# A fused two-block network: order of work around the last recurrent block, at the head groups' starts and in the last head group

## The edit

Seven things are changed, all in the order of work; what is computed stays the same.

- The last recurrent block has a function of its own on ScalarE. Its four gate sigmoids wait for block 14's b instead of its y, have a semaphore step each, and a dummy sigmoid stands ahead of them. TensorE's first chunk waits for each bank by itself. The splits of y (`y_hi`, `y_lo`) are laid in pieces between the steps of the block's chain, with VectorE now splitting weight units 2 and 3 in place of GpSimd.
- Gate rows 0 to 5 are made between units 4 to 7 of the first `lru_out` chunk, rows 6 and 7 behind it; the second chunk waits for each of its banks by itself.
- At the head groups' starts ScalarE makes the first exponentials ahead of the third and fourth head's query and key copies, and the silu of the gate chunk behind the second step's work of the next group.
- VectorE splits unit 35 of a group after the first combination of the next group.
- In the last group VectorE combines step s + 1 after output s - 1, and the splits stand between the maxima and that output; ScalarE's splits stand ahead of the exponentials.
- Ten instead of twelve output units are laid between the last group's steps, and the other two behind its last product with v.
- The last four gate rows are made within and right behind the last group's steps, ahead of the normalization; a dummy square root stands ahead of them on ScalarE.

```diff
--- before.py
+++ after.py
@@ -287,7 +287,7 @@
 
 def shared_lo(name, u):
 
-    return name == "lru_out" and u < 4 or u % 2 == 1 and (name == "lru_out" and u >= 32 or name == "att_in" and u < 16)
+    return name == "lru_out" and u < 2 or u % 2 == 1 and (name == "lru_out" and u >= 32 or name == "att_in" and u < 16)
 
 
 SPLIT_BEFORE = []
@@ -302,6 +302,9 @@
     _made[_pool] += 1
 SPLIT_UNITS = [U for U, by in enumerate(LO_BY) if by is not None]
 AHEAD = 5
+
+
+ROWS_BEFORE = {4: (0, 1), 6: (2, 3), 7: (4, 5)}
 
 
...
@@ -590,7 +594,7 @@
         OUT_UNITS = ([(c, u) for c in range(2) for u in range(OUT_AHEAD)] + [(c, u) for c in range(2) for u in range(OUT_AHEAD, 8)]
                      + [(c, u) for c in range(2, 4) for u in range(8)])
         OUT_DONE = [max(j for j, unit in enumerate(OUT_UNITS) if unit[0] == c) + 1 for c in range(4)]
-        OUT_FILL = ((0,), (1, 2), (3,), (4, 5), (6,), (7, 8), (9,), (10, 11))
+        OUT_FILL = ((0, 1), (2,), (3,), (4,), (5,), (6,), (7,), (8, 9))
         block = ctx.enter_context(nc.Block())
 
         def landed(U, i=None, per=0):
@@ -1141,13 +1145,18 @@
                     pe.wait_ge(s_ylo, k + 1)
                 return ft(k, m)
             all_tiles = lambda c: [(m, 4 * ((c + 1) % 2) + m) for m in range(4)]
-            pe.wait_ge(s_sg, KT + 1)
-            product("lru_out", 0, KT, CHUNK, all_tiles(0), lru_y)
-            pe.wait_ge(s_gs, KT + 2)
-            for j in range(8):
-                gate_row(j, j % 4, j - 3 if j >= 4 else 0)
-            pe.wait_ge(s_gbe, 8)
-            product("lru_out", 1, KT, CHUNK, all_tiles(1), ft)
+            for u in range(8):
+                for j in ROWS_BEFORE.get(u, ()):
+                    if j == 0:
+                        pe.wait_ge(s_gs, KT + 2)
+                    gate_row(j, j % 4, j - 3 if j >= 4 else 0)
+                multiply(UNIT0["lru_out"] + u, 2 * u, 2, KT, CHUNK, all_tiles(0), lru_y,
+                         hold={m: (s_ri, m + 1) for m in range(4)} if u == 0 else None)
+            for j in range(6, 8):
+                gate_row(j, j % 4, j - 3)
+            for u in range(8):
+                multiply(UNIT0["lru_out"] + 8 + u, 2 * u, 2, KT, CHUNK, all_tiles(1), ft,
+                         hold={m: (s_gbe, 5 + m) for m in range(4)} if u == 0 else None)
             pe.wait_ge(s_re, RES0["lru_out"] + 1)
             product("lru_out", 2, KT, CHUNK, all_tiles(2), ft)
 
@@ -1302,21 +1311,27 @@
                 multiply(UNIT0["att_out"] + j, 2 * u, 2, KT, CHUNK, [(m, 2 * ((c + 1) % 2) + m) for m in range(TT)], att_y,
                          tile_done=s_gd if j == len(OUT_UNITS) - 1 else None)
             last = GROUPS - 1
-            pe.wait_ge(s_e2, 4 * GROUPS)
             for s in range(8):
                 if s < 7:
                     scores(last, s + 1)
                 if s:
                     weights_values(last, s - 1)
                 for n, j in enumerate(OUT_FILL[s]):
+                    if j == 0:
+                        pe.wait_ge(s_e2, 4 * GROUPS)
                     if j == OUT_AHEAD:
                         pe.wait_ge(s_dqe, 4 * GROUPS)
                     out_unit(j)
                     if n == 0:
                         weights_transposes(last, s)
+                        if s == 7:
+                            gate_row(8, 4, 0)
+                            gate_row(9, 5, 0)
             weights_values(last, 7)
-            for j in range(8, 12):
-                gate_row(j, 4 + j % 2, j - 1 if j >= 10 else 0)
+            gate_row(10, 4, 9)
+            gate_row(11, 5, 10)
+            for j in range(OUT_FILL[7][-1] + 1, 2 * OUT_AHEAD):
+                out_unit(j)
             pe.wait_ge(s_oe, 8 * GROUPS)
             for q in range(2):
                 pe.wait_ge(s_oy, GROUPS + q)
@@ -1616,9 +1631,6 @@
             def lru_block(b, ahead, i=None):
 
                 n = lambda plus: b + plus if i is None else i * 2 + (b + plus)
-                if ahead is None:
-                    act.wait_ge(s_wused, UNIT0["lru_out"])
-                    y_hi(0, 4, FTH, YL)
                 act.wait_ge(s_gt, n(1))
                 act.wait_ge(s_y, n(2))
                 for j in range(4):
@@ -1630,33 +1642,58 @@
                 for d in range(2):
                     ins = act.activation(LW[:, d, :], RI[:, 2 * d, :], ACT.Tanh, scale=BV[:, b % 2, 9 + d:10 + d])
                 ins.then_inc(s_ab, 1)
-                if ahead is not None:
-                    hi(ahead, UNIT, i, 8)
+                early = 1 if i is not None else 2
+                for u in range(early):
+                    hi(ahead + u, UNIT, i, 8)
                 act.wait_ge(s_w2, n(1))
                 act.activation(LWF, LWF, ACT.Sqrt, scale=-1.0).then_inc(s_sqr, 1)
-                if ahead is not None:
-                    for u in range(1, 4):
-                        hi(ahead + u, UNIT, i, 8)
+                for u in range(early, 4):
+                    hi(ahead + u, UNIT, i, 8)
+
+            def last_lru_block():
+
+                act.activation(SC[:, 438:439], ident[:, 0:1], ACT.Sigmoid)
+                act.wait_ge(s_wused, UNIT0["lru_out"])
+                y_hi(0, 2, FTH, YL)
+                act.wait_ge(s_gt, KT)
+                act.wait_ge(s_b, KT - 1)
+                for j in range(4):
+                    act.activation(RI[:, j, :], PS[:, 4 + j, :], ACT.Sigmoid, bias=BV[:, 1, 5 + j:6 + j]).then_inc(s_ri, 1)
+                act.wait_ge(s_y, KT + 1)
+                act.activation(SG, PS[:, 3, :], ACT.Sigmoid).then_inc(s_sg, 1)
+                y_hi(2, 6, FTH, YL)
+                act.wait_ge(s_sg, KT + 1)
+                for d in range(2):
+                    act.activation(LA[:, d, :], RI[:, 2 * d, :], ACT.Exp, scale=BV[:, 1, 9 + d:10 + d])
+                for d in range(2):
+                    ins = act.activation(LW[:, d, :], RI[:, 2 * d, :], ACT.Tanh, scale=BV[:, 1, 9 + d:10 + d])
+                ins.then_inc(s_ab, 1)
+                his("lru_out", [4])
+                y_hi(8, 4, FTH, YL)
+                act.wait_ge(s_w2, KT)
+                act.activation(LWF, LWF, ACT.Sqrt, scale=-1.0).then_inc(s_sqr, 1)
+                his("lru_out", [5])
+                y_hi(12, KT - 13, FTH, YL)
 
             with act.Fori(0, KT // 2 - 1) as i:
                 for b in range(2):
                     lru_block(b, UNIT0["lru_in"] + 8 + 4 * b, i)
             lru_block(KT - 2, UNIT0["lru_out"])
-            lru_block(KT - 1, None)
+            last_lru_block()
 
             def gate_rows_out(dest, j, bank):
 
                 act.wait_ge(s_gb, j + 1)
                 act.copy(dest[:, j % 4 * CHUNK:(j % 4 + 1) * CHUNK], PS[:, bank, :]).then_inc(s_gbe, 1)
 
-            y_hi(4, KT - 5, FTH, YL)
-            his("lru_out", range(4, 6))
+            his("lru_out", range(6, 8))
             act.wait_ge(s_y, KT + 2)
             y_hi(KT - 1, 1, FTH, YL)
             act.dma_start(CX, t["ctx_2"].rearrange("b (t p) d -> p (b t) d", p=P)).then_inc(s_cx2, 16)
-            his("lru_out", range(6, 12))
             for j in range(8):
                 gate_rows_out(G_LAT if j < 4 else G_CTX, j, j % 4)
+                if j % 2:
+                    his("lru_out", {1: (8, 9), 3: (10,), 5: (11,), 7: ()}[j])
             his("lru_out", range(12, 16))
 
             def lru_squares(c):
@@ -1695,7 +1732,7 @@
 
             def take_chunk(i, part, dest, tiles, bank, silu=False):
 
-                act.wait_ge(s_wused, i * 32 + (UNIT0["att_in"] + 32 + 8 * part + 8))
+                act.wait_ge(s_wused, i * 32 + (UNIT0["att_in"] + (0 if silu else 32) + 8 * part + 8))
                 for m in range(tiles):
                     ins = act.activation(dest[:, m, :], PS[:, bank + m, :], ACT.Silu) if silu else act.copy(dest[:, m, :], PS[:, bank + m, :])
                 ins.then_inc(s_dqe, 1)
@@ -1745,14 +1782,16 @@
                         y_hi(2 * (u - 28), 2, DYH, DYT)
                 if tail:
                     act.wait_ge(s_dye, GROUPS - 1)
-                for j in range(4):
+                for j in range(2):
                     att_hi(i, [32 + j])
-                    if tail and j < 2:
+                    if tail:
                         y_hi(8 + 2 * j, 2, DYH, DYT)
                     qk_out(i, j)
-                    if j == 2:
-                        exponentials(i, 0, 1)
-                take_chunk(i, 3, RG, 2, 0, silu=True)
+                exponentials(i, 0, 1)
+                qk_out(i, 2)
+                att_hi(i, [34])
+                qk_out(i, 3)
+                att_hi(i, [35])
 
             att_hi(-1, range(5, 10))
             for u, behind in ROWS_IN_KEYS.items():
@@ -1770,6 +1809,8 @@
                     att_hi(i, [2 * s + 4])
                     weights_out(i, s)
                     att_hi(i, [2 * s + 5])
+                    if s == 1:
+                        take_chunk(i, 3, RG, 2, 0, silu=True)
                     if s == 3:
```

(77 more changed lines are left out.)

## What the kernel has to compute

```python
def rglru_mixer(h_lat, h_ctx, w_in, conv_w, conv_b, gate_w, gate_b, lam, w_out, need_ctx_out):
    u_lat, g_lat = jnp.split(h_lat @ w_in, 2, axis=-1)
    ...
    xc_lat = dwconv(u_lat, conv_w, conv_b)        # likewise for the context
    # per direction d: r, i = sigmoid(xc @ gate_w[d] + gate_b[d]); log_a = -8 r softplus(-lam[d])
    #   a = exp(log_a); b = sqrt(-expm1(2 log_a)) * (i * xc); h = scan(a * h + b)
    ...
    y_lat = ((outs_lat[0] + outs_lat[1]).astype(h_lat.dtype) * jax.nn.silu(g_lat)) @ w_out
    y_ctx = ...                                   # the same with w_out

def diff_attend(q, k, v, lam):
    s = jnp.einsum("bhcqd,bhckd->bhcqk", q, k).astype(jnp.float32)
    p = jax.nn.softmax(s, axis=-1)
    attn = p[:, :, 0] - lam * p[:, :, 1]
    return jnp.einsum("bhqk,bhkv->bhqv", attn.astype(v.dtype), v)

# attention layer: q, k, v, g = split(h @ w_in); q and k normalized and rotated;
# y = (rms_norm(o, subln_g) * (1 - lam_init) * silu(g)) @ w_out
# after each layer: x = x + gate * y
```

## The kernel as it stood

| | before |
|---|---|
| median of 3 runs | 2581.56 us (2578.78 to 2582.4) |
| profiled execution | 2581.66 us, span 2579.9 us |
| TensorE matmul busy | 2506.0 us, 97% of the span |
| VectorE, ScalarE, GpSimd busy | 56%, 46%, 10% |
| mean granted TensorE clock | 0.991 |
| DMA | mean 166 GB/s |
| chain that ended last | TensorE 89%, ScalarE 4%, VectorE 4%, issue 2%, DMA 1% |

### One profiled run, no edit

One profiled execution on the slowest core, in us unless ns is written; L12 is line 12 of the kernel. 1 busy time (PEld: TensorE's weight loads), 2 busy tenths in 40 slices (PEclk: granted clock), 3 DMA queues, 4 the chain that ended last, 5 costly groups with the idle time before them and its releaser, 6 DMA issues.

```text
span 2579.9 us, 31491 instructions
## 1 busy us (share of the span) xinstructions
PE 2506.0 (97%) x12080; PEld 1957.0 (76%) x12080; DVE 1445.9 (56%) x1903; ACT 1180.1 (46%) x1739; POOL 270.9 (10%) x142
## 2 busy tenths in 40 slices
PE   6999999999999999999999999899999999999979
PEld 5887777777777666788877777688887877878757
DVE  4644445555545545466777676644745375654754
ACT  6444334553444434456655555424525344252542
POOL 0000000000000000002555554200300000000000
PEclk9999999999999999999999999999999999999999
DMA  6567777736788788875333333324434243342324
GB/s 219 179 188 262 242 237 254 245 107 218 240 266 268 271 281 283 280 241 164 91 94 96 92 92 90 107 81 139 146 94 138 82 122 101 94 131 87 117 90 131
DMA packets 277314, 429.42 MB, mean 166 GB/s; under 512 B 14518, under 2 KB 93132, under 8 KB 276044
## 3 DMA queue, kind: packets, MB, share of 16 engines
q1 hardware_dynamic: 275788, 422.28, 51.8%
q10 hardware_dynamic: 1408, 5.51, 0.5%
HBM read 425.64 MB, written 2.10 MB: 166 GB/s over the span
## 4 chain that ended last, share of the span: by engine, by line
PE 89%; ACT 4%; DVE 4%; issue 2%; DMA 1%; SPq 0%; ACTq 0%; DVEq 0%
PE ps L733 63%; PE ps L1114 11%; PE ps L806 3%; PE ps L1097 2%; ACT ring_hi L1348 1%; PE ps L884 1%; PE ps L911 1%; PE ps L1238 1%; PE ps L1220 1%; PE ps L784 1%; PE ps L1069 1%; PE ps L817 1%; DMA ring<-in_od_w_in 1%; DVE ring_lo L1820 1%; PE ps L896 1%
## 5 line engine op out<-in xcount | busy, mean ns | idle before, releaser
L1348 ACT CAST ring_hi<-ring 128x1024 fp32r<-128x1024 f32 (+2 forms) x598 | 619.4, 1038 | 1039.6 <-PE ps L733 598.2
L1820 DVE TENSOR_TENSOR ring_lo<-ring,ring_hi 128x1024 fp32r<-128x1024 f32 (+2 forms) x518 | 624.7, 1212 | 782.4 <-ACT ring_hi L1348 779.6
L733 PE MATMUL ps<-ring_hi,act_hi 128*128 128x512 f32 (+2 forms) x1272 | 513.7, 404 | 10.1 <-issue 4.4
L733 PE MATMUL ps<-ring_hi,act_lo 128*128 128x512 f32 (+2 forms) x1272 | 493.3, 388 | 0.0
L733 PE MATMUL ps<-ring_lo,act_hi 128*128 128x512 f32 (+2 forms) x1272 | 491.9, 387 | 0.0
L733 PE MATMUL ps<-ring_hi,features_hi 128*128 128x512 f32 x1152 | 460.2, 399 | 11.6 <-ACT second_block L1626 8.0
L733 PE MATMUL ps<-ring_hi,features_lo 128*128 128x512 f32 x1152 | 451.3, 392 | 0.0
L733 PE MATMUL ps<-ring_lo,features_hi 128*128 128x512 f32 x1152 | 451.0, 391 | 0.0
L733 PEld LDWEIGHTS ps<-ring_hi,act_hi 128*128 128x128 f32 x1272 | 240.3, 189 | 112.6 <-issue 47.9
L733 PEld LDWEIGHTS ps<-ring_hi,act_lo 128*128 128x128 f32 x1272 | 240.2, 189 | 51.0
L733 PEld LDWEIGHTS ps<-ring_hi,features_hi 128*128 128x128 f32 x1152 | 217.8, 189 | 75.8 <-issue 18.9
(11 more groups left out here) (256 smaller groups left out, 2431.0 us busy)
## 6 DMA issues: line engine op xcount, KB each, us to landing
ring<-in_mod_w SPq DMA_DIRECT2D x192, 512.0 KB, 5.1
ring<-in_att_w_in SPq DMA_DIRECT2D x128, 512.0 KB, 3.7
ring<-in_ev_w_in SPq DMA_DIRECT2D x104, 512.0 KB, 4.7
ring<-in_od_w_in SPq DMA_DIRECT2D x96, 512.0 KB, 5.5
ring<-in_lru_w_in SPq DMA_DIRECT2D x64, 512.0 KB, 4.1
ring<-in_ev_w_out SPq DMA_DIRECT2D x40, 512.0 KB, 4.3
ring<-in_lru_w_out SPq DMA_DIRECT2D x40, 512.0 KB, 3.7
ring<-in_od_w_out SPq DMA_DIRECT2D x36, 512.0 KB, 4.9
```

The lines of the kernel that those rows point to most:

```text
L733: mm = pe.matmul(PS[:, bank, 0:n], a, w[:, k - k0, :], start=(k == k_first and j == 0), stop=(k == k_last and j == 2))
L1348: act.copy(high(U, n), raw(U, n)).then_inc(s_hi, 1)
L1820: dve.tensor_tensor(out=low(U, n), in0=raw(U, n), in1=high(U, n).bitcast(F32), op=ALU.subtract).then_inc(s_lo, 1)
```

## Measured

Change in run time: -1.5%.

The kernel with the change takes 2541.36 us (median of 4 runs, 2540.54 to 2541.92) against 2581.67 us before; the ratio is 0.9846, with a 95% interval of 0.9829 to 0.9863. The profiled execution took 2540.54 us, with a span of 2538.7 us. TensorE is busy for 98% of it, and its share of the chain that ended last grew from 89% to 94%.

A forecast was written before the change was run, and what follows sets the result against it. TensorE, busy for 97% of the span, was taken to bound the kernel, so only its idle or slow time could return. The terms 3 + 2 + 5 + 12 = 22 us led from 2581.6 to 2560 us, range 2550 to 2573.

The forecast's parts named there:

- The recurrent block's start: At the last recurrent block TensorE idles 8.0 us; the product would then wait only for y 0 and 1: 3 us off.
- The gate rows: At the next product the gate rows idle 2.5 us; put between units they should lose most of it: 2 us.
- The group starts: At four head-group starts, an earlier exponential and later silu take about 1.2 us each of 1.5 us idle: 5 us.
- The last group: Last head group and stretch behind: shorter VectorE chain and covered normalization return 8 of 14.3 us idle, plus 4 lost clock.
- The 3 us of idle that were to stay in the tail: In the tail, the last unit's split still follows the unit four before it, so some 3 us of idle stay.
- The case against: Splits ahead of last y copies and reordered VectorE chain delay last group and tail; near 2590 us; chance of slower 0.06.

## Afterwards

### Why the direction was right and the size was not

The change made the kernel 40 us faster, from 2581.7 to 2541.4 us; the forecast was 22 us, and the time lies under the foot of its range. It was argued that TensorE alone bounds the kernel, and that the change gives back what TensorE idles, or works slowly after idling, in three places: around the last recurrent block, at the head groups' starts and in the last head group. That held. The main cause of the gain is that nearly all of this lost time came back, most of it in the last head group: from the last projection units ahead of it to the product behind it, 94.8 us became 72.0, by 13.6 us of idle time and 9.2 us of slow matmuls. The step that failed is the size of the terms: every gain was put too small, that of the last group by most, and for three of them part of the reason was wrong or left out.

- **The recurrent block's start: 3 us forecast, 7.0 measured.** It was read that the product would wait only for the first two y, which VectorE splits right behind block 14's scan; the scan was put where it had ended before. But it ended sooner. Before the change three scans took 6.77 us, while GpSimd split weight units beside them; after it 2.59 us, with GpSimd idle, and what the product then waits for, 0.9 us, is the first bank's sigmoid. Two things took GpSimd's splits away from the scans, and the forecast left both out: VectorE takes over two of its four weight units, and ScalarE writes the high part of its second unit earlier, so that this split is out of the scans' way. With the two units alone put back on GpSimd the kernel took 2543.2 us, 1.9 more, and the product started 1.7 us later, with the scans still at 2.59 us, as the second split stayed early. The other 5.3 us are that split's earlier time and the order of sigmoids, y splits and banks; no run took them apart.
- **The gate rows: 2 us forecast, 5.8 measured.** The rows' own waits gave 3.1 us (10.25 us between the chunks before, 7.12 us for the rows after). The rest is the clock: the eight units of the first chunk took 46.5 us before and 43.9 after, since they no longer follow 8 us of idle. The forecast priced lost clock in the last group only, though the window at the recurrent block already showed a granted clock of 0.94. With the recurrent block's and gate rows' part of the change alone the kernel took 2566.3 us, and both of these gains were there, 12.8 us in the trace.
- **The group starts: 1.2 us each forecast, 1.6 measured** (4.8 us over three). The reason given, an earlier first exponential and a later silu, fits the trace: TensorE's idle time there, 1.5 us, is gone. No run took this part by itself, so the reason is argued.
- **The last group: 13 us forecast with its start, 22.8 measured.** First the size was wrong: 8 of 14.3 us of idle time and 4 us of lost clock were counted; the trace gave 13.6 (of 16.8, with the group's start) and 9.2. Of the two reasons one held: VectorE's chain sets the step, and it shortens when the next combination stands right behind the outputs. What stood between was each step's weight splits; they now belong to buffers that the step before has freed, and so can stand ahead of the exponentials and of the outputs. With the splits put back, nothing else, the kernel took 2552.9 us, 11.6 more: exponentials, ScalarE's split, VectorE's split, combination and maxima then follow on one another, and a step takes 6.4 us in place of 5.35. The other reason failed: the two units moved behind the heads were to cover the normalization. With all twelve units back within the steps the kernel took 2541.3 us, as long as with the change. What shortens the tail is above all the gate rows ahead of the normalization, which the forecast did not price: with them late it took 2544.8 us, and 2546.8 us with the units back as well.
- **The 3 us of idle that were to stay in the tail** did stay: 2.2 us, the wait for the last y, whose split on VectorE starts at 2477.39 us behind that of the last weight unit.
- **The case against** was that the splits ahead of the last y copies and the new VectorE order would hold the last group up. They did not: beside that wait the trace lists 1.0 us of waiting of TensorE in it.

What stays open: in the last group's stretch, splits (11.2 us) and rows with units (7.0 us) make 18.2 of the 22.8 us. The other 4.6 were not separated; the group's own start, like the other three, and a square-root table loaded ahead are in them. Nor was it tried whether the parts add up. And 2.2 us of the difference between the two profiled executions lie ahead of all changed code. Of the six other executions traced, two show none of it and four 1.6 to 2.5 us, so it is a difference of executions, and a gain read from two traces can be off by as much.

### What to carry to other kernels

When one engine bounds a kernel and its idle pieces are listed, price each piece twice, with the slow work that follows it in the window's granted clock; here nearly all of it came back where the new order took the wait out of the chain. Where a chain goes round between two engines, look for work that stands between its links without being needed in this step: weight splits between the exponentials and the combination cost 11.6 us over eight steps, though they waited for TensorE hardly longer in all (5.7 against 5.2 us). Splitting for buffers that the step before has freed is what lets them stand elsewhere. When work moves between VectorE and GpSimd, don't carry the old durations over, and ask when GpSimd's work starts, not only how much there is: three scans took 6.77 us among its splits and 2.59 us with the same four units split earlier or later.

### What the runs showed of the hardware

VectorE's operations on two tensors in SBUF took 1.7 to 3.9 times as long where they found a split running on GpSimd: the product for b 2.00 us in place of 1.21, three scans 6.77 in place of 2.59, a sum of 512 columns 2.66 in place of 0.69. A scan that had begun when the split did, 0.07 us later, kept its 0.75 us. The convolution's three taps, which read one input from PSUM, took 0.75 us each, the one ahead of a split (before the change, from 1617.33 us on) as the two beside it (the split began at 1618.08 us). The Trainium skill, "SBUF — State Buffer", section "Who interferes with whom", says that a VectorE instruction with two SBUF inputs and a GpSimd instruction that reads SBUF lock each other out of a shared port pair; the traces agree, with the numbers above.

TensorE's granted clock did not follow the idle time alone. In the last group before the change, an idle piece of 2.35 us was followed by matmuls of 0.63 us, where they otherwise take 0.39, for 3.5 us at a granted clock of 0.53 (2440.90 to 2444.40 us), and the whole stretch had a clock of 0.89. With the splits put back into the same step, idle pieces of 2.69 and 2.82 us stood in the same stretch of the execution traced, and its clock was 1.00. The Trainium skill, "TensorE: Matmul & The Clock Gate", section "What's actually happening", has the array at 1.2 GHz after idling and at 2.4 GHz when busy; the slow matmuls agree with its lower level, and which idle pieces lead to it these runs don't settle.
